# A decoder layer on eight cores: first transfers in halves on two queues, segment weights in two halves, other orders on ScalarE

**Profile.** One profiled execution on the slowest core, in us unless ns is written; L12 is line 12 of the kernel. 1 busy time (PEld: TensorE's weight loads), 2 busy tenths in 40 slices (PEclk: granted clock), 3 DMA queues, 4 the chain that ended last, 5 costly groups with the idle time before them and its releaser, 6 DMA issues.

```text
span 342.3 us, 4768 instructions; the slowest of 8 cores (339.0 to 342.3 us)
## 1 busy us (share of the span) xinstructions
PE 320.6 (94%) x1784; PEld 277.9 (81%) x1784; DVE 218.6 (64%) x353; ACT 160.2 (47%) x275; POOL 138.7 (41%) x118
## 2 busy tenths in 40 slices
PE   8699999999999878999999889998999999999990
PEld 6588888999988767888888677888788989898860
DVE  0798997999488251896524495257786444463946
ACT  2332337760643515343548535474464372565530
POOL 1000000620347772787971865631320260737422
PEclk9899999999999989999999999999999999999996
DMA  7999994120125541346352543465399090637401
GB/s 188 320 331 326 342 319 159 56 60 9 56 69 124 153 115 39 95 122 152 96 132 85 127 132 98 136 214 205 77 274 318 21 283 25 197 111 194 175 0 61
DMA packets 21656, 51.32 MB, mean 150 GB/s; under 512 B 2433, under 2 KB 3713, under 8 KB 21378
## 3 DMA queue, kind: packets, MB, share of 16 engines
q1 hardware_dynamic: 19906, 44.91, 43.5%
q10 hardware_dynamic: 1728, 6.12, 5.7%
HBM read 50.50 MB, written 0.52 MB: 149 GB/s over the span
## 4 chain that ended last, share of the span: by engine, by line
PE 77%; DVE 6%; DMA 6%; ACT 5%; POOL 4%; issue 2%; POOLq 0%; ACTq 0%; DVEq 0%
PE banks L507 17%; PE banks L509 16%; PE banks L508 16%; PE banks L548 4%; PE banks L549 4%; PE banks L542 4%; DVE gd L1499 3%; DMA raw<-w_first 3%; POOL wl L467 3%; DMA raw<-w_xbc 3%; PE banks L676 2%; PE banks L841 2%; PE banks L661 1%; ACT wh L940 1%; PE banks L515 1%
## 5 line engine op out<-in xcount | busy, mean ns | idle before, releaser
L467 POOL TENSOR_TENSOR wl<-raw,wh 128x512 fp32r<-128x512 f32 (+1 forms) x79 | 105.1, 1348 | 186.4 <-ACT wh L940 186.3
L940 ACT ACTIVATE wh<-raw 128x512 fp32r<-128x512 f32 (+1 forms) x89 | 53.2, 618 | 88.5 <-PE banks L509 32.6
L507 PE MATMUL banks<-uh,wh 128*128 128x512 f32 (+1 forms) x112 | 43.5, 389 | 2.0 <-ACT xs L1068 1.8
L509 PE MATMUL banks<-uh,wl 128*128 128x512 f32 (+1 forms) x112 | 42.7, 381 | 0.0
L508 PE MATMUL banks<-ul,wh 128*128 128x512 f32 (+1 forms) x112 | 42.7, 381 | 0.0
L1383 DVE SCALAR_TENSOR_TENSOR cx<-banks,colv_sb,cx 128x1023 f32<-128x1023 f32 (+2 forms) x21 | 26.9, 1282 | 0.7
L507 PEld LDWEIGHTS banks<-uh,wh 128*128 128x128 f32 x112 | 21.5, 192 | 6.3 <-issue 2.2
L1294 DVE CUSTOM_DVE_ANT_0 wada<-wada,crow,colv_sb 128x1024 f32<-128x1024 f32 x16 | 20.0, 1282 | 9.3 <-ACT crow L948 5.1
L548 PE MATMUL banks<-ul,wh 128*128 128x512 f32 x64 | 24.9, 389 | 0.0
L549 PE MATMUL banks<-uh,wl 128*128 128x512 f32 x64 | 24.9, 389 | 0.0
L509 PEld LDWEIGHTS banks<-uh,wl 128*128 128x128 f32 x112 | 21.5, 192 | 4.0
(11 more groups left out here) (258 smaller groups left out, 759.1 us busy)
## 6 DMA issues: line engine op xcount, KB each, us to landing
raw<-w_z SPq DMA_DIRECT2D x32, 256.0 KB, 2.7
wada<-w_ada_rows SPq DMA_DIRECT2D x7, 1024.0 KB, 14.0
raw<-w_xbc SPq DMA_DIRECT2D x16, 256.0 KB, 2.7
raw<-w_out SPq DMA_DIRECT2D x16, 256.0 KB, 4.2
more<-w_out SPq DMA_DIRECT2D x16, 256.0 KB, 4.8
wgate<-w_gate ACTq DMA_DIRECT2D x8, 512.0 KB, 6.4
xin<-xt SPq DMA_DIRECT2D x7, 512.0 KB, 14.4
raw<-w_qb SPq DMA_DIRECT2D x9, 256.0 KB, 2.8
```

The costliest lines, as they stand in the source:

```text
L467: pool.tensor_tensor(lo, raw_of(b), hi.bitcast(F32), ALU.subtract).then_inc(w_split, 1)
L507: pe.matmul(dst, ah, bh, start=start, stop=False)
L509: return pe.matmul(dst, al, bh, start=False, stop=stop)
L940: act.activation(split_to(b)[0], raw_of(b), ACT.Copy).then_inc(w_hi, 1)
```

**Old kernel.**

- median of 3 runs: 343.67 us (343.33 to 344.25)
- the profiled execution, device time: 343.99 us
- its span on the slowest core (4): 342.3 us
- spans of the cores: 339.0 to 342.3 us
- PE busy: 320.6 us, 94%
- DVE, ACT, POOL busy: 64%, 47%, 41%
- chain that ended last: PE 77%, DVE 6%, DMA 6%, ACT 5%, POOL 4%

**Computes.**

```python
mod = c @ w_ada + b_ada                      # shift, scale, gate
u = x * (1 + scale) + shift
q_lat, kv_lat, z_attn, xbc, dt_raw, z_ssm = split(u @ w_in)
o_attn = mla(q_lat, kv_lat) * silu(z_attn)   # 8 heads, causal softmax
# state-space branch, 16 heads, chunks of 128
xs, bm, cm = split(silu(causal_conv4(xbc)))
decay = exp(tril(a_cum[l] - a_cum[s]))       # segments
y = ((cm @ bm.T) * decay * dt) @ xs + cm @ state * exp(a_cum) + d_skip * xs
o_ssm = rms_norm(y * silu(z_ssm))
out = layer_norm(alpha * x + gate * (concat(o_attn, o_ssm) @ w_out))
```

**Modification.** The first transfers: the second half of the first modulation weights moves from SP's to ScalarE's queue, the first weight tile from ScalarE's to SP's, and the first x tile is cut into column halves, one on each queue, with a semaphore of its own for the half that is used first. Fewer warm-up products come at the start, and those that stood behind the wait for the first weight tile now stand in front of it, behind the arrival of the first modulation weights. In the middle stage, ScalarE's jobs at several places move from behind the weight copy to in front of it, the segment exponential with its two table loads among them. VectorE's `segment_weights` takes eight heads at a time: the first half goes ahead of the subtraction of the rotated keys, the second behind the scaling of the seventh tile; `turned_keys` goes ahead of the second segment part, and the last convolution ahead of the third key subtraction. GpSimd's own work stays as it is, so its segment parts are made where they were. At the end the gate sum is split into a rounded part (ScalarE) and the rest (VectorE), and four products of rounded operands replace two of plain fp32; one output block moves behind the gate sums, and the subtraction of block 30 behind the last head pair.

```diff
-WARM = (9, 8, 6, 3)
+WARM = (5, 8, 4, 3)
-OUT_AROUND = ((2, 2, 2), (2, 2, 2), (2, 2, 2), (1, 0, 0))
-OUT_LAST = (3, 3, 3)
+OUT_AROUND = ((2, 2, 2), (2, 2, 2), (2, 2, 2), (1, 0, 1))
+OUT_LAST = (3, 3, 2)
...
+        (gate_h, gate_l), _ = at(where["kth"], [("gate_h", [P, D], F32R), ("gate_l", [P, D], F32R)])
...
                     sp.dma_start(wada[:, 0, 0], ada_in_d[0, :, 0, 0:D]).then_inc(ada_first, 16)
-                    sp.dma_start(wada[:, 0, 1], ada_in_d[0, :, 1, 0:D]).then_inc(ada_in[0], 16)
...
             def first_inputs(k):
+                weights(k)
                 if k == 0:
+                    sp.dma_start(xin[:, 0, HB:S], xt_in[0, :, HB:S]).then_inc(x_in[0], 16)
                     return
-                weights(k)
...
             pe.wait_ge(crow_ready, 2)
+            pe.wait_ge(ada_first, 16)
+            warm(WARM[2])
+            pe.wait_ge(mod_ready, 1)
+            warm(WARM[3])
             for k in range(KT):
                 h, l = split_to(k)
                 pe.wait_ge(w_hi, k + 1)
                 if k == 0:
-
-                    warm(WARM[2])
-                    pe.wait_ge(mod_ready, 1)
-                    warm(WARM[3])
...
-                    pe.wait_ge(g_ready, 1)
+                    pe.wait_ge(g_ready, 2)
...
-                pe.wait_ge(gate_used, KT)
+                pe.wait_ge(gate_split, n + 1)
...
-                pe.matmul(bk(n), ones[:], gacc[:, n * HB:(n + 1) * HB], start=True, stop=True).then_inc(gate_mm, 1)
+                pe.matmul(bk(n), ones_r, gate_h[:, n * HB:(n + 1) * HB], start=True, stop=False)
+                pe.matmul(bk(n), ones_r, gate_l[:, n * HB:(n + 1) * HB], start=False, stop=True).then_inc(gate_mm, 1)
...
-            act.dma_start(xin[:, 0], xt_in[0, :, 0:S]).then_inc(x_in[0], 16)
-            act.dma_start(raw_of(0), weight_source(0)).then_inc(w_in[0], 16)
+            act.dma_start(wada[:, 0, 1], ada_in_d[0, :, 1, 0:D]).then_inc(ada_in[0], 16)
+            act.dma_start(xin[:, 0, 0:HB], xt_in[0, :, 0:HB]).then_inc(x_first, 16)
...
-            after(AT_X[2, 1] + 1, own_x, 0)
+            before(AT_X[2, 1], own_x, 0)
...
-            after(AT_X[3, 0], latent_keys_high)
             before(AT_X[3, 0], keep_state, 0)
-            after(AT_X[3, 0], table, "silu_and_others")
-            after(AT_X[3, 0], silu, 4)
+            before(AT_X[3, 0], table, "silu_and_others")
+            before(AT_X[3, 0], silu, 4)
+            before(AT_X[3, 0], latent_keys_high)
...
-            after(AT_X[5, 1], table, "natural_log_exp_and_others")
-            after(AT_X[5, 1], segment_exp)
-            after(AT_X[5, 1], table, "silu_and_others")
+            before(AT_X[5, 1], table, "natural_log_exp_and_others")
+            before(AT_X[5, 1], segment_exp)
+            before(AT_X[5, 1], table, "silu_and_others")
             for i in range(2):
-                after(AT_X[5 + i, 0] - 1, rope_keys_high, i)
+                before(AT_X[5 + i, 0] - 1, rope_keys_high, i)
                 if i == 0:
-                    after(AT_X[7, i] - 1, keys_high, i)
-            after(AT_X[6, 1] - 1, query_latent_high)
+                    before(AT_X[7, i] - 1, keys_high, i)
+            before(AT_X[6, 1] - 1, query_latent_high)
...
+            def gate_high():
+
+                act.wait_ge(gate_used, KT)
+                act.wait_ge(s_max, HEADS)
+                for n in range(2):
+                    c = slice(n * HB, (n + 1) * HB)
+                    act.activation(gate_h[:, c], gacc[:, c], ACT.Copy).then_inc(gate_hi, 1)
...
+                    if p == 3 and ct == 0:
+                        gate_high()
...
-            def segment_weights():
+            def segment_weights(g):
                 dve.wait_ge(seg_exp, 1)
-                for h in range(SSM_H):
+                for h in range(8 * g, 8 * g + 8):
...
             segments(0)
+            turned_keys()
             segments(1)
-            turned_keys()
...
             conv(7)
+            segment_weights(0)
             rope_keys_low(1)
-            segment_weights()
             query_latent_low()
             weighted(5)
             conv(8)
             keys_low(0)
             weighted(6)
+            segment_weights(1)
             keys_low(1)
+            conv(9)
             keys_low(2)
-            conv(9)
             keys_low(3)
...
+            def gate_low():
+                dve.wait_ge(gate_used, KT)
+                for n in range(2):
+                    c = slice(n * HB, (n + 1) * HB)
+                    dve.wait_ge(gate_hi, n + 1)
+                    dve.tensor_tensor(gate_l[:, c], gacc[:, c], gate_h[:, c].bitcast(F32), ALU.subtract).then_inc(gate_split, 1)
...
                 gate_part(2 * p + 1)
+                if p == 3:
+                    gate_low()
...
                 if p == 3:
-                    low(30)
                     gate_out(0)
...
+            low(30)
             gate_out(1)
```

More of the change, by code:

```diff
@@ L230, in both @@
             return pair[i][:].rearrange("p a b -> p (a b)")
-        a_split, u_half = sem("a_split"), sem("u_half")
+        a_split, x_first, u_half = sem("a_split"), sem("x_first"), sem("u_half")
         c_in, cols_in = sem("c_in"), sem("cols_in")
@@ L274, in build_program @@
         gate_mm, gate_ready, gate_used = sem("gate_mm"), sem("gate_ready"), sem("gate_used")
+        gate_hi, gate_split = sem("gate_hi"), sem("gate_split")
         xo_scaled, res_gated, res_added, yn_scaled = (sem(n) for n in ("xo_scaled", "res_gated", "res_added", "yn_scaled"))
@@ L952, in _ @@
                 if k == 0:
-                    act.wait_ge(x_in[0], 16)
+                    act.wait_ge(x_first, 16)
                     act.activation(uh[:, 0, 0:HB], xin[:, 0, 0:HB], ACT.Identity, bias=modc[:, 0:1],
@@ L1322, in input_again @@
                 dve.wait_ge(mod_ready, k + 1)
+                if k == 0:
+                    dve.wait_ge(x_first, 16)
                 dve.wait_ge(x_in[k % 3], 16 * (k // 3 + 1))
```

**Predicted.** TensorE, busy nearly throughout, was taken as the bound, so only its stalls pay. Core 1: 341.8 - 0.9 - 2.4 + 0.4 + 0.2 - 0.2 = 338.9; + 1.7 - 0.3 = 340.3 us, range 338.0 to 342.3.

**Effect.** The edit saved 1.1% of the run time.

The changed kernel took 339.92 us (median of 4 runs, 339.82 to 340.76) where the kernel before took 343.82 (343.33 to 344.25) beside it: ratio 0.9892, 95% interval 0.9871 to 0.9913, so faster by more than the 0.3% that can be told from no change. The forecast was 340.3. Some executions fall into a slower state, in which the cores of a die run at a lower clock; all times and ratios here are of the others. The profiled execution took 340.76, 1.8 more than its span.

A forecast was written before the change was run, and what follows sets the result against it.

The forecast's parts named there:

- Start, 0 taken: First transfers: the transfer stream hides the earlier start, 0 on core 1, bounds a loss of 1.0 and a gain of 1.0.
- Third x tile, -0.9: ScalarE's jobs moved ahead of a waiting weight copy free the transposes at 136.60: 0.9 gained, bounds 0.7 and 0.9.
- TensorE arrives earlier and waits longer: 0 gained: At TensorE's 1.84 stall for an x copy (124.29): only the copy of the tile before moves, so 0 gained.
- Segments, -2.4 and -3.3: Query transposes, SiLUs and scaled tile: moved exponential and split segment weights gain 2.4 on core 1, 3.3 on core 4.
- Charge for the segment parts, 0.2: VectorE's two parts of eight pieces, 3.8 to 4.8 us each, delay TensorE by 0.2 for both, bounds 0 and 2.0.
- The rival with caught pieces: VectorE's segment parts: pieces caught more, mean 0.66, a wait of 1.0 in each part, 342.1; chance 0.12.
- Table loads: ScalarE before the sixth x tile's weight copy: two loads of 1.28 and an exponential of 1.92 fill 4.5, without drains.
- Last convolution, +0.4: Convolution ahead of the third key subtraction makes the transposes at 231.60 come 0.4 later, bounds 0 and 0.6.
- Gate and end, -0.2: At the end, split gate sum with shorter products and one output block moved: 0.2 gained, bounds 0 and 0.9.
- head outputs and everything behind slide one for one: At the end: happens if VectorE's eighth gate step is not done when ScalarE rounds the gate sum; no size given.

The follow-up runs named there:

- 512 KB less: Changed kernel with half of the last (eighth) modulation weights not transferred, against the kernel before: 341.0 us, ratio 0.9861.
- the one block: Changed kernel with all 16 segment weights in one block ahead of the second rotated keys, against the kernel before: 348.47 us, ratio 1.0108.
- the run without it: Changed kernel with the second x tile's copy one place ahead, before the weight copy that waits for its transfer, against the kernel before: 335.03 us, ratio 0.9725.
- the start alone: Kernel before with only the new first transfers and warm-up products, against the kernel before: 344.17 us, ratio 0.9988.
- the run with the old start: Changed kernel with the old first transfers and warm-up products, against the kernel before: 340.72 us, ratio 0.9891.

**Why the prediction was right or wrong.**

The forecast was 338.9 and 338.5 for the two spans; they are 339.0 and 338.6. That the sum is so good is luck: its misses cancel. On core 1 the third tile fell 0.5 short and 0.8 were not seen at all, and the segments, the charge, the start and the convolution came out 1.2 better together.

- **Start, 0 taken.** Measured -0.15 and +0.28 at the first x tile. The choice holds in the profile and in the two runs on it, but the reason was too narrow: the start does carry 0.4 to 0.9 as far as 97 on the mean, and is lost between there and 117, about 0.4 of it at the wait for GpSimd near 101, not at the transposes near 71. The order of issue gave nothing in the time, while 512 KB less gave 0.9 at the second x tile. The rule of the Trainium skill, DMA: Bandwidth & Descriptors, "Issuing engines are not separate DMA queues", that a second issuer saves issue time only, agrees with that.
- **Third x tile, -0.9.** Mis-sized: from the first to the third x tile the profile shows -0.41 and -0.48 on cores 1 and 4, and nothing on the mean over all eight (38.02 before, 38.00 after). The 0.89 behind the SiLU is gone, as argued, and TensorE no longer waits for the moved copy. The step that failed is "TensorE arrives earlier and waits longer: 0 gained": it took the stall to grow by no more than the arrival came forward. It grew by 1.1 and 1.2. On core 4 TensorE arrived 0.3 sooner, and the x copy came 0.9 later, since the weight copy in front of it did (124.26 against 123.36), whose transfer SP had issued 1.0 later (121.72 against 120.68). On core 1 each side has half. The clock was left out as well: behind this wait it fell on four of the eight cores before and on seven after; on cores 1 and 4 it fell both times.
- **Segments, -2.4 and -3.3.** Mis-sized: -3.1 and -4.0 from the fifth to the seventh tile. Each of the three waits was worth 0.15 to 0.35 more than was taken for it. On core 4 the query transposes gained 1.03 (row 0.88), the sixth tile 0.97 (0.76 taken), the scaled tile 2.04 (1.7). Why is not shown; the first product behind a wait takes 0.47 where others take 0.39 (timeline above, 125.20), which is a part of it. The clock is not: on cores 1 and 4 it was 1.00 in the 4 us behind each of the three waits in the kernel before.
- **Charge for the segment parts, 0.2.** 3.60 and 4.34 lie in the 3.8 to 4.8 that were taken, or below, and no matmul waited: 0. The rival with caught pieces did not come, but its mechanism is real: in the one block a wait of 5.5 came of it. The Trainium skill, SBUF — State Buffer, "Terms", has VectorE and GpSimd take turns at a port pair for whole instructions; the five pieces from 191.09 on, of which four were caught, took 5.46 beside GpSimd's row, and a caught one lasted about as long as one of GpSimd's subtractions (1.30 to 1.32), which agrees.
- **Table loads.** 4.5 were taken for load, exponential and load; from 176.99 to the weight copy at 181.52 it is 4.53. The drain of 1.38 per switch that the Trainium skill, ScalarE: Activation LUTs, "What ACT_TABLE_LOAD costs", adds is not in these rows, and the measurement decides.
- **Last convolution, +0.4.** +0.28 and +0.25; undone, it gave 0.22. It lies directly in front of the last key transposes: on core 1 they begin 0.49 after the product before them instead of 0.23.
- **Gate and end, -0.2.** -0.14 on core 1, +0.38 on core 4. The case was named ("head outputs and everything behind slide one for one"), as a sign of being wrong too, and not priced. On core 4 the gate steps ended at 322.11, only 2.8 sooner than in the kernel before (324.90), while TensorE was 4.1 ahead; the rounding then stood in front of a context copy that was due.
- **Not seen at all:** core 1 lost 0.8 between 234 and 268. ScalarE's copy of output weights waited 5.24 for its transfer there (2.8 to 3.2 on the other cores). An exponential and the squares for the norm were queued behind it, VectorE's work behind those, and the row maximum behind that, for which TensorE waited 0.51 at 256.84. The other traces bear it out: the stretch is longer only where that copy waited over 4.6, and the more so the longer (39.37 to 40.01 above).

**What to carry to other kernels.**

A short copy that needs no transfer must stand ahead of every copy that waits for one; on an in-order engine its place in the list can cost or save more than its length (here 0.26 us of copy decided over some 5). Price a stall of the busy engine above its row, as what follows it may run slower, on some cores and not on others, and look first at the stalls that a change leaves standing. An earlier start is worth only what is left of it at the next waits for weights, here the one near 101 and what follows it.

**What the runs showed of the hardware.**

A wait of 3.0 us of TensorE cost 4.8 on core 1 by the run without it: behind it ten products of 512 columns took the 3.95 from 125.30 to 129.25, most of them 0.43 apart, and only then came the pace of 0.23, at which ten take 2.3. The granted clock was 0.60 over 125 to 129; without the wait it was 1.00 there. The kernel before has that too, behind 1.9 (0.65 on core 1). It does not follow every such wait: in the traces with the copy in its old place, the clock fell on 6 of 16 cores where the wait was 1.7 to 2.0 (the kernel before and the start alone) and on 33 of 48 where it was 2.6 to 4.1; where it stayed at 1.00 among the 48, as on core 0 of the changed kernel, the wait cost 0.2 to 0.3 more than its length. Why it falls on one core and not on the next stays open. GpSimd and VectorE slow each other, not one the other: on core 1 of the run with the old start two gate steps took 3.51 beside a subtraction of 2.38, where one such step earlier on that core took 1.28, and GpSimd's subtraction just before 1.29.
